# Scores of two heads at once, in the two halves of TensorE's rows

### What is the reference?

```python
def chunk_attend(q, k, v, bias, key_valid):
    s = jnp.einsum('bnqhd,bnkhd->bnhqk', q, k).astype(jnp.float32) * (HEAD_DIM ** -0.5)
    s = s + bias.astype(jnp.float32)[None, None]
    if key_valid is not None:
        s = jnp.where(key_valid[None, :, None, None, :], s, NEG_INF)
    p = jax.nn.softmax(s, axis=-1).astype(v.dtype)
    return jnp.einsum('bnhqk,bnkhd->bnqhd', p, v)
...
    x = x + jnp.concatenate([o_attn, o_conv], axis=-1) @ w_out
    h = rmsnorm(x, g_ffn)
    x = x + (jax.nn.silu(h @ w_gate) * (h @ w_up)) @ w_down
```

### What does the change do?

The keys and queries of two heads stay in their halves of the rows: a key tile has high parts of both heads and low parts of both (`kp[:, n % 2, 0]` and `[1]`), and each is split by one instruction over 128 partitions where there were two over 64. `score` takes two turns (two heads, the same queries): three passes, each as two matmuls of 64 rows, one in each half, into two score buffers. Turns go in pairs, and the runs' high and low passes are parted so that a `turn` can stand between them. The third buffer is used from turn 12, and turns 15 and 16 are scored as a pair. `fill` is gone. The sample's copies of queries and keys move from VectorE to ScalarE. Buffers, banks, semaphore counts and the order of the bias loads follow.

```diff
 C_ALL = C_SMASK + OTHER_S
 
-WARM, FILL = 11, 4
+WARM = 11
...
-SAMPLE_TURN = 15
+SAMPLE_TURN = 14
 TURNS = list(range(SAMPLE_TURN)) + ["sample"] + list(range(SAMPLE_TURN, STEPS))
 TURN_OF = {s: t for t, s in enumerate(TURNS)}
 NTURN = len(TURNS)
-THREE = 11
-BUF = [t % 2 if t <= THREE else (t - THREE + 1) % 3 for t in range(NTURN)]
+THREE = 12
+BUF = [t % 2 for t in range(THREE)] + [2, 0, 1, 2, 0]
...
-RUN_TAPS, TURN_TAPS = 3, 3
-LN_SUM, LN_MEAN, LN_VAR = 7, 9, 10
-X_BANK = 5
+RUN_TAPS, PAIR_TAPS = 3, 6
+X_BANK = 3
 LOG_EXP, SIGMOID, SILU = "natural_log_exp_and_others", "sigmoid_and_others", "silu_and_others"
 W_S = DEC
 
-NEGATE_AT = {1: W_QK + 6, 2: W_QK + 7, 4: W_OUT, 5: W_OUT + 1}
+NEGATE_AT = {0: W_QK + 6, 1: W_QK + 7, 2: W_OUT, 3: W_OUT + 1}
...
-        q_hi = place(at, "q_hi", [P, 2, 2, OWN], F32R)
-        q_lo = place(at, "q_lo", [P, 2, 2, OWN], F32R)
+        q_hi = place(at, "q_hi", [P, 2, OWN], F32R)
+        q_lo = place(at, "q_lo", [P, 2, OWN], F32R)
+        at = [start + 2 * size([P, 2, 2, OWN])]
...
-        o_psum = ctx.enter_context(nc.psum_tensor("o_psum", [P, 512], F32))
-        r_psum = ctx.enter_context(nc.psum_tensor("r_psum", [P, 512], F32))
+        c_psum = ctx.enter_context(nc.psum_tensor("c_psum", [P, 1024], F32))
+        o_psum = c_psum[:, 0:512]
...
+        def step(s):
+
+            n, i = divmod(s, 4)
+            p, e = divmod(i, 2)
+            return n, p, e
...
+        def scored_at(t):
+
+            return t // 2 + 1 if t <= SAMPLE_TURN else 9
...
+            def load_bias(n, p, heads=2):
+
+                for e in range(heads):
+                    if n:
+                        sp.wait_ge(shifted, TURN_OF[4 * (n - 1) + 2 * p + e] + 1)
+                    sp.dma_start(bias(2 * n + e)[:, p, :], band_bias[2 * n + e, :, p, :]).then_inc(bias_in[2 * e + p], 16)
 
             def load_last_bias():
 
...
-            pool.memset(q_lo[:, :, :, :].bitcast(F32), 0.0).then_inc(setup, 1)
...
+            def run_high(r):
+
                 n, i, c0, c1, out = run_of(r)
                 if r == 0:
 
@@ -697,41 +719,43 @@
                 else:
...
-                unit = W_QK + 2 * n + (i > 0)
-                last = project(unit, out[:, 0:c1 - c0], lambda k: a_hi[:, k, c0:c1], lambda k: a_lo[:, k, c0:c1],
-                               range(KD))
+                project_high(W_QK + 2 * n + (i > 0), out[:, 0:c1 - c0], lambda k: a_hi[:, k, c0:c1],
+                             lambda k: a_lo[:, k, c0:c1], range(KD))
+
+            def run_low(r):
+
+                n, i, c0, c1, out = run_of(r)
+                last = project_low(W_QK + 2 * n + (i > 0), out[:, 0:c1 - c0], lambda k: a_hi[:, k, c0:c1], range(KD))
                 last.then_inc(unit_done if i in (0, 3) else keys_done, 1)
 
-            def score(t):
-                s = TURNS[t]
-                out = scores(t)
-                if t == 1:
-
-                    pe.wait_ge(v_ready, 4)
-                elif t == THREE + 1:
-                    pe.wait_ge(run_evac, RUNS)
-                elif t >= 2:
-
-                    pe.wait_ge(t_copied, turn_before(t) + 1)
-                if s == "sample":
-                    score_sample(out)
-                    return
-                h, p = divmod(s, 2)
-                n, e = divmod(h, 2)
-                if s == 0:
-                    pe.wait_ge(setup, 4)
+            def score(turns):
+
+                for t in turns:
+                    if t in (0, 1):
+
+                        pe.wait_ge(v_ready, 4)
+                    elif t == THREE:
+                        pe.wait_ge(run_evac, RUNS)
+                    else:
+
+                        pe.wait_ge(t_copied, turn_before(t) + 1)
+                n, p, _ = step(TURNS[turns[0]])
 
                 pe.wait_ge(run_lo, 4 * n + 4)
                 c = p * P
-                for q, first in ((q_hi, True), (q_lo, False)):
-                    lhs = q[:, n % 2, e, c:c + P]
-                    pe.matmul(out[:, S0:S_NEAR], lhs, kp[:, n % 2, e, c:c + FAR], start=first, stop=not first)
-                    last = pe.matmul(out[:, S_NEAR:S0 + BAND], lhs, kp[:, n % 2, e, c + FAR:c + BAND],
-                                     start=first, stop=not first)
+                for q, m in ((q_hi, 0), (q_hi, 1), (q_lo, 0)):
+                    for o0, o1, c0 in ((S0, S_NEAR, c), (S_NEAR, S0 + BAND, c + FAR)):
+                        for t in turns:
+                            rows = half(step(TURNS[t])[2])
+                            last = pe.matmul(scores(t)[:, o0:o1], q[rows, n % 2, c:c + P],
+                                             kp[rows, n % 2, m, c0:c0 + o1 - o0], start=q is q_hi and m == 0,
+                                             stop=q is q_lo)
                 last.then_inc(scored, 1)
...
+                    if n == 2:
+                        pe.wait_ge(ln_centred, FT)
...
-            score(0)
-            for t in range(THREE):
-                if t == LN_MEAN:
-
-                    pe.wait_ge(run_evac, RUNS - 2)
-                    pe.wait_ge(ln_sum, 1)
-                    column_mean(bank(7)[:, 0:W], ones_c, ssum[:, 0:W]).then_inc(ln_mean, 1)
-                if t + AHEAD < RUNS:
-                    run(t + AHEAD)
-                if t == LN_VAR:
-                    pe.wait_ge(ln_added, 3)
-                    column_mean(bank(7)[:, 0:W], ones_c, ln_squares(0)).then_inc(ln_var, 1)
-                score(t + 1)
-                if t and pv_pair(t - 1) is not None:
...
-            def fill(n):
-                for i in range(n):
-                    pe.matmul(bank(6)[:, 0:P], ones_d[:, :], ident[:, :], start=True, stop=True)
-
+            score((0, 1))
+            for k in range(4):
+                if k == 2:
+                    weigh(0)
+                run(AHEAD + 2 * k)
+                turn(2 * k)
+                run_high(AHEAD + 2 * k + 1)
+                turn(2 * k + 1)
+                run_low(AHEAD + 2 * k + 1)
+                score((2 * k + 2, 2 * k + 3))
+            weigh(1)
+            run_high(13)
+            turn(8)
+            turn(9)
+            run_low(13)
+            pe.wait_ge(ln_sum, 1)
             pe.wait_ge(out_lo, 2)
-            fill(FILL // 2)
-            score(12)
-            score(13)
+            column_mean(bank(6)[:, 0:W], ones_c, ssum[:, 0:W]).then_inc(ln_mean, 1)
+            score((10, 11))
+            run(14)
+            turn(10)
+            run_high(15)
             turn(11)
-            fill(FILL // 2)
-            score(14)
+            run_low(15)
+            weigh(2)
+            pe.wait_ge(run_evac, RUNS - 2)
+            pe.wait_ge(ln_added, 3)
+            column_mean(bank(7)[:, 0:W], ones_c, ln_squares(0)).then_inc(ln_var, 1)
+            score((12, 13))
+            score_sample()
             turn(12)
-            weigh(2, (1, 2, 3))
-            score(SAMPLE_TURN)
             turn(13)
-            weigh(2, (4, 0, 5))
-            score(16)
-            turn(14)
+            score((15, 16))
             turn(SAMPLE_TURN)
             weigh_sample()
+            turn(15)
             turn(16)
             turn_sample()
             weigh(3)
@@ -1072,15 +1096,23 @@
                 act.wait_ge(run_evac, r + 1)
...
                 if n >= 2:
 
-                    act.wait_ge(scored, 4 * (n - 1))
-                for e in range(2):
-                    if i == 0:
-                        for o in range(2):
-                            last = act.activation(q_hi[half(o), n % 2, e, :], qT[half(e), 0:OWN], ACT.Copy)
-                    else:
-                        c1 = min(c1, HALO + OWN)
-                        last = act.activation(kp[half(e), n % 2, e, c0:c1], kT[half(e), n % 2, c0:c1], ACT.Copy)
-                    last.then_inc(run_hi, 1)
+                    act.wait_ge(scored, 2 * (n - 1))
+                if i == 0:
+                    act.activation(q_hi[:, n % 2, :], qT[:, 0:OWN], ACT.Copy).then_inc(run_hi, 1)
+                else:
+                    c1 = min(c1, HALO + OWN)
+                    act.activation(kp[:, n % 2, 0, c0:c1], kT[:, n % 2, c0:c1], ACT.Copy).then_inc(run_hi, 1)
+
+            def pack_sample(r):
+
+                n, i, _, _, _ = run_of(r)
+                if i == 0:
+                    for e in range(2):
+                        r0 = 2 * OWN_S * n + OWN_S * e
+                        last = act.activation(qx[half(e), n, r0:r0 + OWN_S], qT[half(e), OWN:W], ACT.Copy)
+                    last.then_inc(x_packed, 1)
+                elif i == 3:
+                    act.activation(kx[:, n, :], kT[:, n % 2, HALO + OWN:NT], ACT.Copy).then_inc(x_packed, 1)
 
...
+            act.wait_ge(setup, 3)
             for r in range(AHEAD - 1):
                 pack_high(r)
+                pack_sample(r)
             highs(W_QK + 4, W_QK + 6)
+            pack_high(AHEAD - 1)
             exponential(0)
-            pack_high(AHEAD - 1)
-            for t in range(THREE):
-                if t + AHEAD < RUNS:
```

(255 more changed lines are left out.)

1 line of the change is left out of this document (removed).

### What does the profiler show before the change?

One profiled execution on the slowest core, in us unless ns is written; L12 is line 12 of the kernel. 1 busy time (PEld: TensorE's weight loads), 2 busy tenths in 40 slices (PEclk: granted clock), 3 DMA queues, 4 the chain that ended last, 5 costly groups with the idle time before them and its releaser, 6 DMA issues.

```text
span 389.3 us, 7185 instructions; the slowest of 8 cores (388.1 to 389.3 us)
## 1 busy us (share of the span) xinstructions
PE 374.7 (96%) x2886; PEld 355.7 (91%) x2886; DVE 241.2 (62%) x480; ACT 221.8 (57%) x378; POOL 105.6 (27%) x76
## 2 busy tenths in 40 slices
PE   8999999999999998899999999999999999999992
PEld 7899877899889996699899999999999999999991
DVE  3779984998997987626955445445435452454533
ACT  4595677865666577735875454554544554454431
POOL 2001202123020041000034453454354353444420
PEclk9999999999999999999999999999999999999998
DMA  7998689893989789508556565555555556666613
GB/s 207 318 305 230 176 133 271 209 229 84 253 193 232 170 253 249 104 0 247 188 179 198 165 193 189 172 199 171 180 198 166 192 184 199 186 206 214 179 46 110
DMA packets 23513, 73.74 MB, mean 189 GB/s; under 512 B 3476, under 2 KB 4116, under 8 KB 23352
## 3 DMA queue, kind: packets, MB, share of 16 engines
q1 hardware_dynamic: 19160, 58.06, 48.6%
q0 software_dynamic: 4032, 14.68, 16.8%
q10 hardware_dynamic: 288, 0.53, 0.4%
HBM read 71.07 MB, written 2.45 MB: 189 GB/s over the span
## 4 chain that ended last, share of the span: by engine, by line
PE 70%; DVE 12%; DMA 10%; ACT 4%; issue 2%; SPq 1%; DVEq 0%; POOL 0%
PE s_psum L562 9%; PE s_psum L563 9%; PE s_psum L567 9%; PE a_psum L563 6%; PE a_psum L567 6%; PE a_psum L562 6%; DMA w_hi<-w_units 6%; DVE y L1284 4%; PE r_psum L562 3%; PE r_psum L563 3%; PE r_psum L567 3%; PE o_psum L766 2%; DVE y L1306 2%; DMA gains_xu<-x_u 2%; PE o_psum L563 2%
## 5 line engine op out<-in xcount | busy, mean ns | idle before, releaser
L493 POOL TENSOR_TENSOR w_lo<-w_raw,w_hi 128x1024 fp32r<-128x1024 f32 x32 | 79.9, 2498 | 135.4 <-ACT w_hi L941 135.4
L941 ACT ACTIVATE w_hi<-w_raw 128x1024 fp32r<-128x1024 f32 x81 | 85.3, 1054 | 28.0 <-DMA w_raw<-w_units 27.8
L1237 DVE TENSOR_TENSOR w_lo<-w_raw,w_hi 128x1024 fp32r<-128x1024 f32 x49 | 61.0, 1245 | 28.8 <-ACT w_hi L941 28.8
L562 PE MATMUL s_psum<-f_hi,w_hi 128*128 128x260 f32 x168 | 41.3, 283 | 0.0
L563 PE MATMUL s_psum<-f_lo,w_hi 128*128 128x260 f32 x168 | 41.3, 283 | 0.0
L1284 DVE SCALAR_TENSOR_TENSOR y<-u,cst,y 128x256 f32<-128x256 f32 x80 | 33.8, 480 | 0.7
L512 POOL DMA_DIRECT2D w_lo<-w_units x14 | 12.9, 922 | 74.7 <-ACT w_lo L946 63.7
L563 PEld LDWEIGHTS s_psum<-f_lo,w_hi 128*128 128x128 f32 x168 | 31.7, 189 | 0.0
L562 PEld LDWEIGHTS s_psum<-f_hi,w_hi 128*128 128x128 f32 x168 | 31.5, 188 | 0.0
L1201 ACT ACTIVATE p_hi<-tmp 128x260 fp32r<-128x260 f32 x22 | 9.3, 422 | 31.7 <-DVE tmp L1575 31.7
L1197 ACT ACTIVATE tmp<-tmp 128x260 f32<-128x260 f32 x22 | 9.3, 422 | 27.3 <-DVE tmp L1568 27.3
(11 more groups left out here) (335 smaller groups left out, 1071.8 us busy)
## 6 DMA issues: line engine op xcount, KB each, us to landing
w_raw<-w_units SPq DMA_DIRECT2D x81, 512.0 KB, 3.8
w_hi<-w_units POOLq DMA_DIRECT2D x14, 512.0 KB, 10.1
w_lo<-w_units POOLq DMA_DIRECT2D x14, 512.0 KB, 8.2
comb<-band_bias SPq DMA_DIRECT2D x14, 320.0 KB, 7.2
xh<-x_h SPq DMA_DIRECT2D x4, 482.0 KB, 7.9
xt_halo<-x_t SPq DMA_DIRECT2D x1, 1536.0 KB, 9.2
cache<-cache_kT SPq DMA_DIRECT2D x1, 1024.0 KB, 7.4
cache<-cache_v SPq DMA_DIRECT2D x1, 1024.0 KB, 16.9
```

The lines of the kernel that those rows point to most:

```text
L493: pool.tensor_tensor(w_lo[:, n % SLOTS, :], w_raw[:, n % SLOTS, :], w_hi[:, n % SLOTS, :].bitcast(F32), ALU.subtract).then_inc(lo_done["po ...
L562: pe.matmul(out, wh, hi(k), start=start and k == kts[0], stop=False)
L941: act.activation(w_hi[:, n % SLOTS, :], w_raw[:, n % SLOTS, :], ACT.Copy).then_inc(hi_done, 1)
L1237: dve.tensor_tensor(w_lo[:, n % SLOTS, :], w_raw[:, n % SLOTS, :], w_hi[:, n % SLOTS, :].bitcast(F32), ALU.subtract).then_inc(lo_done["dve ...
```

### How fast was the old version?

| | before |
|---|---|
| time, median of 3 runs | 393.15 us (392.77 to 393.21) |
| the profiled execution: span of the slowest core | 389.3 us |
| the other cores | 388.1 to 389.0 us |
| TensorE busy | 374.7 us, 96% |
| VectorE busy | 241.2 us, 62% |
| ScalarE busy | 221.8 us, 57% |

### What did the forecast say?

TensorE was taken as the limit nearly to the end, waiting only around the last turns. With +0.2 us before the tail and -0.9 us in it, about -0.7 us, the forecast was 392.5 us, range 390.3 to 395.0 us.

### Did it help?

New time over old: 1.0114, so slower.

| | before | changed |
|---|---|---|
| time, median of 4 runs | 393.17 us (392.77 to 393.21) | 398.02 us (396.13, 397.30, 398.74 and 440.72) |
| ratio to before, without the run of 440.72 us | | 1.0114 (95% interval 1.0077 to 1.0151) |
| span of the slowest core, profiled | 389.3 us | 394.3 us |
| mean granted clock of the cores, profiled | 0.994 to 0.997 | 0.978 to 0.989 |

What follows compares the result with a forecast made beforehand.

Steps and rivals of the forecast that it cites:

- the tail would be 0.9 us shorter: From the last run to the last weighting, the chain was put at 17.3 us, against 18.2 us before.
- Ahead of the tail 0.2 us more: Before the last run's end: +1.1 for turns, -1.8 for six pairs, +1.2 for waits, -0.3 for an old wait.
- the sample's turn must wait for both shifts of the last pair: At the end of the attention, the sample's turn comes only after both shifts; no separate size given.
- the dropped fills are a saving of up to 1.2 us: On TensorE, eight fill matmuls go, another 1.2 us, part of which only filled waits.
- each of six pairs would wait 0.2 us for VectorE, 1.2 us in all,: A pair's first turn needs two shifts, a split and a normalization, against one 2.9 us run of 24 matmuls.
- a pair's scores take 0.8 to 1.0 us instead of 1.2: On TensorE, three passes of 640 columns for two heads at once; eight pairs save 1.6 to 3.0 us.
- the halves of the rows might not run together, at 396.5 us,: In the scores, a pair costs six passes, 1.6 to 1.8 us; eight add about 4 us. Slower overall: chance 0.32.

### Why was the prediction wrong?

The main cause: in the last turns of the attention the new order makes TensorE wait, at most 2.3 us in one piece, for shares of the last pairs and of the sample, and there the granted clock falls from 1.00 to 0.50, that is from 2.4 to 1.2 GHz, for 7 to 14 us by core. In the mean span of cores 0 to 3, over 6 runs and more of each kernel, the kernel before took 388.8 us and the changed one 393.2 us, 4.4 us more. With the waits filled by matmuls without a use, and the order as it was, the clock stayed at 1.00 and it took 390.1 us: 3.1 of the 4.4 us came back. With two orders mended besides (the sample's normalization and copy ahead of the last pair's shifts and exponentials, and ScalarE's negation of a weight tile behind a pair's exponentials) it took 387.1 us, 1.7 us less than before.

- **That the tail would be 0.9 us shorter** is the step that failed. From the end of the last run to the last weighting (the tail) the prediction had 17.3 us, against 18.2 us before. It was 22.4 us on core 1 of the changed kernel (145.4 to 167.8 us). Two errors are in it. The larger is the clock: no term of the sum stands for matmuls at half the clock. With fills, at the full clock, the same order took 19.0 us on that core, so the clock is 3.4 us of the 5.1. The other 1.7 us are the place of the sample's normalization and copy. With these two put first and nothing else moved, the tail took 17.3 us on the two cores whose clock stayed at 1.00. The prediction gives only the sum of its chain, so which item of it was short is not known. TensorE's waits in the tail, added up from the timelines of the slowest cores, are 7.2 us, against 3.5 us before. Ahead of the tail 0.2 us more were forecast, and the last run's low passes came 0.7 us later (144.9 against 144.2 us, mean of eight cores).
- **That the sample's turn must wait for both shifts of the last pair** was foreseen, and the wait was 2.3 us. What was missed is that it need not: with the sample's normalization and copy put first, nothing else moved, the kernel took 3.7 us (+-1.2) less. At the full clock the tail is 1.7 us shorter by it; the rest is the clock, which did not fall on two of the four profiled cores and came back earlier on the others (0.987 instead of 0.980 in the mean). These 3.7 us and the 3.1 us of the fills are partly the same time: both edits shorten TensorE's idleness.
- **That the dropped fills are a saving of up to 1.2 us** did not hold. The kernel before gained nothing clear of the scatter without them (388.6 against 388.9 us, +-0.8, clock 1.00). In the new order, with longer waits, 18 fills placed in these waits brought back 3.1 us. The prediction took the fills for mere work and did not ask what the clock would do in the waits.
- **That each of six pairs would wait 0.2 us for VectorE, 1.2 us in all,** was wrong in its place, and that the sum is of the right size is luck. Between 104 and 145 us TensorE did not wait at all. But the second pair's scores waited 0.4 to 1.8 us, by core, for a copy on ScalarE that stood behind a negation, which waited for a transfer; before, the wait there was 0.5 us. With the negation after the exponentials that wait was gone and the kernel took 1.1 us (+-0.9) less.
- **That a pair's scores take 0.8 to 1.0 us instead of 1.2** was a little too good: 1.08 us. Eight pairs save 1.0 us, where 1.6 to 3.0 us were forecast (its own figures give 1.6 to 3.2). The estimate came from 256 columns at 0.11 to 0.12 us, their pace in the middle of a row of matmuls; the first and the last of a pair's matmuls of 64 rows each cost about 0.1 us more.
- **That the halves of the rows might not run together, at 396.5 us,** was named as the strongest way to be slower. It was not the way: matmuls of the two heads start at the same 151.39 us. The Trainium skill's page "TensorE: Matmul & The Clock Gate", in the section "Part 3: Packing small matmuls — row/col tiling", says that matmuls in different row groups of the array overlap, with starts about 4 ns apart. The trace agrees that they overlap; the starts here are 0 to 40 ns apart. The price was also added up wrongly. The 4 us count a pair of 1.6 to 1.8 us against the 1.2 us of before, but they were put on a forecast of 392.5 us that already counts on 0.9 us for a pair; eight pairs at 1.7 us would make that about 398.9 us. That the time came out between these figures is luck, as the reason is quite different.

What stays open: the 1.7 us gain over before. Of it 0.9 us lie in the tail (18.4 against 19.3 us from the last run's low passes to the last weighting). How much comes from the pairs' scores (about 1.0 us by the trace) and how much from the changed order was not tried apart. It is a difference of mean spans of four cores; the time of the slowest of eight was not measured at the full clock for the mended kernel. Why the clock fell on one core and not on another after the same waits is open too.

### What carries over to other kernels?

When an order of work makes the main engine wait near the end of a stage, price the matmuls behind the waits at the lower clock too: here waits that were 3.7 us longer cost 3 us in clock on top. Ask of each item in an engine's program order whether what it waits for could be late while a ready item stands behind it; a normalization behind two shifts, and a copy behind a negation, cost 3.7 us (clock included) and 1.1 us. A change that loses as a whole may still hold a gain: find the places that it breaks before it is given up.

### What did the runs show of the hardware?

The clock fell at different times on different cores of one execution of the changed kernel: the stretch from 155 to 160 us had a mean clock of 0.69 on the slowest core, 0.50 on core 0 and 1.00 on core 1, where it fell at about 161 us. On the slowest core it fell at about 157 us, after 4 us in which TensorE had been busy for 1.5 us, with no wait longer than 1.6 us. It stayed at 1.2 GHz for about 10 us there, although TensorE was busy throughout from 164 to 167 us, so it also slowed matmuls after the waits. In the kernel before, run without its fills, where TensorE was busy for 3.3 us and more of each 5 us from 150 to 170, it stayed at 1.00.

Equal waits did not always give an equal clock. With the sample's normalization and copy put first, TensorE waited 1.62, 0.31 and 0.84 us ahead of the last pair's scores on cores 0 and 1 alike; the clock fell on core 1 (0.66 from 155 to 160 us) and stayed at 1.00 on core 0.
